# Rotary embedding inside the query and key projections, block-wise neighbourhood attention, and padded rows left out of the expert gathers

## The diff under test

- The four rotary stages go. ScalarE now copies each projected tile out of PSUM with the halves of a head swapped, and VectorE multiplies PSUM by the cosine, the copy by a sine that carries the sign, and adds, while TensorE makes the next tile. The projections for the differential layer and the second half of the retention use a new stage class, `RopeLinear`.
- Retention queries are made for the 512 latent tokens alone.
- Neighbourhood attention works on blocks of 8 grid rows by 16 grid columns. Queries, keys and values of the latent tokens are put in block order (by GpSimd's copies of H, and as ScalarE takes queries and keys). A query block scores its own block and its neighbours, 256 or 384 keys in place of 512, and the context. One step takes two heads, weighs one head's probabilities on VectorE and the other's on GpSimd, and the steps are three deep; the transposes pass through one PSUM bank in up to three chunks.
- In the experts, places without a token get an index beyond 511, and the gather skips them; those rows keep what lay there.

The diff, cut to its core:

```diff
-    def __init__(self, k, w, rhs, dst, sets, kt=KD, t0=0):
+    def __init__(self, k, w, rhs, dst, sets, kt=KD, t0=0, blocked=None, scale=(1.0,) * 8, spans=((LAT, CTX),) * 8,
+                 rope=None):
         self.k, self.w, self.rhs, self.dst, self.sets, self.t0, self.kt = k, w, rhs, dst, sets, t0, kt
-        self.spans = (LAT, CTX)
+        self.blocked, self.scale, self.spans, self.rope = blocked, scale, spans, rope
...
-                for s, (o, w) in enumerate(self.spans):
+                for s, (o, w) in enumerate(self.spans[t]):
...
-            for s, (o, w) in enumerate(self.spans):
-                a = act.copy(self.dst[:, t, o:o + w], k.ps[:, 2 * s + t % 2, 0:w])
-            a.then_inc(k.sig("out_taken").sem, 1)
+            for s, (o, w) in reversed(list(enumerate(self.spans[t]))):
+                out, src = self.dst[:, t, o:o + w], k.ps[:, 2 * s + t % 2, 0:w]
+                if self.rope is not None and s == 0:
+                    self.rope.turn(act, t, src)
+                    continue
+                if self.blocked is not None and s == 0:
+                    out = out.rearrange("p (b r c) -> p r b c", b=LTT, r=8)
+                    src = src.rearrange("p (r b c) -> p r b c", r=8, b=LTT)
+                a = act.activation(out, src, ACT.Copy, scale=self.scale[t])
+            if self.rope is None:
+                a.then_inc(k.sig("out_taken").sem, 1)
...
-        for s in self.sets:
-            s.finish(dve)
+        for t in range(8):
+            if self.rope is not None:
+                self.rope.apply(dve, t, self.k.ps[:, t % 2, :], self.dst[:, t, 0:T], self.k.sig("out_taken").sem)
+            if self.TURN[t] is not None:
+                self.sets[self.TURN[t]].finish(dve)
+    def gpsimd(self, pool):
+        if self.rope is not None:
+            self.rope.gpsimd(pool)
+        if self.blocked is None:
+            return
+        for c in range(KD):
+            pool.tensor_copy(self.blocked[:, c, :].rearrange("p (b r c) -> p b r c", b=LTT, r=8),
+                             self.k.H[:, c, 0:T].rearrange("p (r b c) -> p b r c", r=8, b=LTT))
...
+                x = self.lat if t < LTT else k.H
                 for c in range(KD):
                     mm = pe.matmul(k.ps[:, 4 + n % 4, :].rearrange("p (a b) -> p a b", a=4),
-                                   lhsT=k.H[:, c, t * P:(t + 1) * P],
+                                   lhsT=x[:, c, t * P:(t + 1) * P],
...
+    def scores_of(self, i, e):
+        q = self.its[i][1]
+        w = self.width(q)
+        o = (i % 2) * 3 * 512
+        lo = (512 - w, 768)[e] if w else (512, 1024)[e]
+        return self.k.ps.rearrange("p a b -> p (a b)")[:, o + lo:o + lo + w + L]
...
+        load(0)
+        load(1)
+        pool.wait_ge(k.sig("stage_data").sem, self.data + 16)
+        for q in range(LTT):
+            mask(0, q)
+        for i, (hp, q) in enumerate(self.its):
+            pool.wait_ge(k.sig("recip_ready").sem, self.r_rdy + i + 1)
+            p = self.p[:, i % 3, 1, 0:self.tiles(q) * P]
+            pool.tensor_scalar(p, p, self.st[:, i % 8, 5:6], None, ALU.mult).then_inc(k.sig("second_probs_ready").sem, 1)
+            if q < LTT and hp < 3:
+                mask(hp + 1, q)
+            if q == LTT and hp + 2 < 4:
+                load(hp + 2)
+    def tensor(self, pe):
+        k = self.k
+        n = len(self.its)
+        def scores(i):
+            hp, q = self.its[i]
+            w = self.width(q)
             if i >= 2:
...
+                pe.wait_ge(k.sig("exp_ready").sem, self.e_rdy + i - 1)
+            def part(e, lo, hi, at):
+                return pe.matmul(self.scores_of(i, e)[:, at:at + hi - lo],
+                                 lhsT=self.QK[e * 64:e * 64 + 64, hp, q * P:(q + 1) * P],
+                                 rhs=self.QK[e * 64:e * 64 + 64, 4 + hp, lo:hi], start=True, stop=True)
+            if w == 0:
+                part(0, T, N, 0)
+                part(1, T, N, 0).then_inc(k.sig("scores_ready").sem, 1)
+                return
+            lo, hi = self.blocks(q)
+            part(0, T, N, w).then_inc(k.sig("context_scored").sem, 1)
+            part(0, lo * P, hi * P, 0)
+            part(1, lo * P, hi * P, L)
+            pe.wait_ge(k.sig("context_scored").sem, self.cx + LTT * hp + q + 1)
+            part(1, T, N, 0).then_inc(k.sig("scores_ready").sem, 1)
+        def turn(i, c):
+            hp, q = self.its[i]
+            if c >= len(self.chunks[i]):
+                return
+            if c == 0:
+                pe.wait_ge(k.sig("probs_ready").sem, self.p_rdy + i + 1)
+                pe.wait_ge(k.sig("second_probs_ready").sem, self.p2_rdy + i + 1)
+            m = self.chunk0[i] + c
+            if m >= 1:
+                pe.wait_ge(k.sig("turned_taken").sem, self.t_tak + m)
+            nt = self.tiles(q)
+            for s, j in enumerate(self.chunks[i][c]):
+                mm = pe.transpose(k.ps[:, 6, s * P:(s + 1) * P], self.p[:, i % 3, j // nt, (j % nt) * P:(j % nt + 1) * P],
                                   k.c("ident"))
             mm.then_inc(k.sig("turned_ready").sem, 1)
...
+        def out(i, part):
+            hp, q = self.its[i]
+            nt = self.tiles(q)
+            cut = (nt + 1) // 2
+            if part == 0:
+                pe.wait_ge(k.sig("turned_taken").sem, self.t_tak + self.chunk0[i + 1])
+                if i >= 1:
+                    pe.wait_ge(k.sig("heads_taken").sem, self.o_tak + i)
+            for j in range(0, cut) if part == 0 else range(cut, nt):
+                for e in range(2):
+                    h, t = 2 * hp + e, self.keys(q, e)[j]
+                    mm = pe.matmul(k.ps[e * 64:e * 64 + 64, 7, 0:P], lhsT=self.V[:, t, h * 64:(h + 1) * 64],
+                                   rhs=self.pt[:, i % 2, (e * nt + j) * P:(e * nt + j + 1) * P],
+                                   start=j == 0, stop=j == nt - 1)
+            if part == 1:
+                mm.then_inc(k.sig("heads_ready").sem, 1)
         scores(0)
...
+        for i in range(n + 3):
+            if 2 <= i < n + 2:
+                turn(i - 2, 0)
+            if i >= 3:
+                out(i - 3, 0)
+            if 2 <= i < n + 2:
+                turn(i - 2, 1)
             if i + 1 < n:
                 scores(i + 1)
...
+            if 2 <= i < n + 2:
+                turn(i - 2, 2)
+            if i >= 3:
+                out(i - 3, 1)
...
+        def largest(i):
+            hp, q = self.its[i]
+            w, st = self.width(q), self.st[:, i % 8, :]
             dve.wait_ge(k.sig("scores_ready").sem, self.s_rdy + i + 1)
...
+            o = (i % 2) * 3
+            if w:
+                dve.wait_ge(k.sig("bias_masked").sem, self.masked + LTT * hp + q + 1)
+                for e in range(2):
+                    s = self.scores_of(i, e)[:, (0, L)[e]:(w, L + w)[e]]
+                    a = dve.tensor_tensor(s, s, self.bm[q][:, e, :], ALU.add)
+                a.then_inc(k.dve.count(), 1)
+                dve.wait_ge(k.dve.sem, k.dve.value())
+                both = k.ps.rearrange("p a b -> p (a b)")[:, o * 512 + 512 - w:o * 512 + 1024 + w]\
+                    .rearrange("p (a b) -> p a b", a=2)
+            else:
+                both = k.ps[:, o + 1:o + 3, 0:L]
+            dve.tensor_reduce(st[:, 0:2], both, AX.X, ALU.max, negate=True).then_inc(k.sig("max_ready").sem, 1)
...
+        for i in range(n + 1):
+            if i < n:
+                largest(i)
+            if i >= 1:
+                weigh(i - 1)
+    def scalar(self, act):
+        k = self.k
         n = len(self.its)
...
+        def exps(i):
+            hp, q = self.its[i]
             st = self.st[:, i % 8, :]
             act.wait_ge(k.sig("max_ready").sem, self.m_rdy + i + 1)
...
+            if i >= 3:
+                act.wait_ge(k.sig("turned_ready").sem, self.t_rdy + self.chunk0[i - 2])
+            for e in range(2):
+                a = act.activation(self.p[:, i % 3, e, 0:self.tiles(q) * P], self.scores_of(i, e), ACT.Exp,
+                                   bias=st[:, e:e + 1], accum_out=st[:, 2 + e:3 + e])
+            a.then_inc(k.sig("exp_ready").sem, 1)
+        def turn(i, c):
+            if c >= len(self.chunks[i]):
+                return
+            act.wait_ge(k.sig("turned_ready").sem, self.t_rdy + self.chunk0[i] + c + 1)
+            if c == 0 and i >= 2:
                 act.wait_ge(k.sig("heads_ready").sem, self.o_rdy + i - 1)
...
+class Rope:
+    def __init__(self, k, dram, half, cos, off, n, scale=1.0):
+        self.k, self.dram, self.half, self.cos, self.scale = k, dram, half, cos, scale
...
+    def turn(self, act, n, src):
+        k, h = self.k, self.half
+        if n >= 2:
+            act.wait_ge(k.sig("rotated_added").sem, self.done + n - 1)
+        for p in range(0, P, h):
+            o = p + h if p // h % 2 == 0 else p - h
+            a = act.activation(self.turned[o:o + h, n % 2, :], src[p:p + h, :], ACT.Copy, scale=self.scale)
```

(160 more changed lines are left out.)

135 lines of the change are left out of this document (45 added, 90 removed).

## The computation

```
hybrid layer:     neighbourhood attention, 8 heads of 64. A latent query sees latent keys whose
                  grid column lies in its window of 16 (plus a relative bias), and all 256 context
                  keys. A context query sees the context keys.
retention layer:  q, k = rope(h @ w_q), rope(h @ w_k); rope turns latent tokens alone (head size 128).
                  The output is needed for latent tokens alone.
differential:     q, k = rope(h @ w_q), rope(h @ w_k), head size 64; q of latent tokens alone.
rope(x):          x * cos + turn(x) * sin; turn swaps the halves of a head and negates one.
experts:          512 tokens x 8 experts = 4096 rows, sorted by expert; each expert's rows are
                  padded to blocks of 128.
```

## Where the time went without the edit

| | before |
|---|---|
| median time of 3 runs | 5358.55 us (5353.62 to 5374.47) |
| time of the profiled execution | 5338.49 us |
| its span | 5336.6 us |
| PE busy | 4601.7 us (86%) |
| DVE, ACT, POOL busy | 1373.5, 904.6, 290.3 us |
| DMA moved | 608.52 MB, mean 114 GB/s |
| granted TensorE clock, mean share of full speed | 0.93 |

### Its profile

How to read it: one execution, slowest core, us unless ns; L and a number is a source line. 1 busy time by engine, 2 the same in 40 slices (tenths; PEclk the granted TensorE clock), 3 DMA queues, 4 the chain that set the end, 5 groups by cost and what they waited for, 6 DMA issues and landing times. The chain is left out here.

```text
span 5336.6 us, 37571 instructions
## 1 busy us (share of the span) xinstructions
PE 4601.7 (86%) x13404; PEld 2303.2 (43%) x13404; DVE 1373.5 (26%) x2472; ACT 904.6 (17%) x1691; POOL 290.3 (5%) x373
## 2 busy tenths in 40 slices
PE   6989799999789988979988886888889789988984
PEld 3445355555443433434434354333334444444442
DVE  1055333310311123043211245444410221111114
ACT  1023111100101011021101053233210111111110
POOL 0010100000100000000000031000000011111113
PEclk8989899999899998989999897888899899999996
DMA  5211311123131011212221060000112168888885
GB/s 222 95 39 55 114 51 51 50 77 137 63 119 41 32 37 43 76 51 75 73 69 52 31 256 32 16 24 20 36 59 71 52 240 320 318 311 312 310 317 215
DMA packets 138945, 608.52 MB, mean 114 GB/s; under 512 B 14464, under 2 KB 16512, under 8 KB 111952
## 3 DMA queue, kind: packets, MB, share of 16 engines
q1 hardware_dynamic: 103056, 472.02, 25.4%
q0 software_dynamic: 25696, 98.25, 5.1%
q10 hardware_dynamic: 10080, 36.70, 1.7%
HBM read 532.47 MB, written 74.45 MB: 114 GB/s over the span
## 5 line engine op out<-in xcount | busy, mean ns | idle before, releaser
L683 PE MATMUL ps<-arena 128*128 128x512 f32 (+1 forms) x2624 | 929.2, 517 | 26.4 <-POOLq L2379 23.0
L494 PE MATMUL ps<-arena 128*128 128x512 f32 (+1 forms) x1760 | 696.1, 557 | 36.7 <-DVEq L2379 22.5
L683 PEld LDWEIGHTS ps<-arena 128*128 128x128 f32 x2624 | 500.7, 191 | 456.4 <-issue 425.4
L2083 PE MATMUL ps<-arena 128*128 128x512 f32 x1120 | 522.7, 620 | 91.3 <-DMA arena<-w_gate_up 89.2
L584 PE MATMUL ps<-arena 128*128 128x512 f32 (+1 forms) x1472 | 487.3, 491 | 35.1 <-ACTq L2379 23.6
L494 PEld LDWEIGHTS ps<-arena 128*128 128x128 f32 x1760 | 335.3, 191 | 397.9 <-issue 349.3
L584 PEld LDWEIGHTS ps<-arena 128*128 128x128 f32 x1472 | 278.5, 191 | 250.7 <-issue 192.5
L2083 PEld LDWEIGHTS ps<-arena 128*128 128x128 f32 x1120 | 215.2, 197 | 355.9 <-issue 328.0
L634 PE MATMUL ps<-arena 128*128 128x512 f32 x768 | 338.0, 603 | 11.7 <-DVEq L2379 10.0
L1243 PE MATMUL ps<-arena 128*128 128x512 f32 x640 | 277.3, 595 | 9.1 <-POOLq L2379 6.8
L2095 PE MATMUL ps<-arena 128*128 128x512 f32 x560 | 252.0, 592 | 1.0 <-DVE arena L2190 1.0
(11 more groups left out here) (274 smaller groups left out, 3899.3 us busy)
## 6 DMA issues: line engine op xcount, KB each, us to landing
arena<-w_gate_up SPq DMA_DIRECT2D x140, 1024.0 KB
arena<-ada SPq DMA_DIRECT2D x144, 512.0 KB, 5.8
arena<-w_down SPq DMA_DIRECT2D x70, 1024.0 KB, 8.9
arena<-ffn_in SPq DMA_DIRECT2D x88, 512.0 KB, 3.6
y_rows<-arena ACTq DMA_DIRECT2D x70, 512.0 KB, 9.4
y_rows<-arena POOLq DMA_DIRECT2D x8, 4096.0 KB, 47.4
arena<-ffn_out SPq DMA_DIRECT2D x32, 512.0 KB, 3.6
arena<-ret_qk SPq DMA_DIRECT2D x16, 512.0 KB, 4.9
```

Source lines behind the costliest of these rows:

```text
L494: mm = pe.matmul(k.ps[:, 2 * s + t % 2, 0:w], lhsT=k.ring[:, u % SLOTS, (c % 8) * P:(c % 8 + 1) * P], rhs=self.rhs[:, c, o:o + w], start=c ...
L683: mm = pe.matmul(k.ps[:, 2 * s + j % 2, 0:w], lhsT=k.ring[:, u % SLOTS, c * P:(c + 1) * P], rhs=k.H[:, c, o:o + w], start=c == 0, stop=c = ...
L2083: mm = pe.matmul(k.ps[:, p, :], lhsT=m.xT[:, p, c, :], rhs=m.WG[:, p, c, :], start=c == 0, stop=c == KD - 1)
```

## On the chip

Run time went down by 3.6%.

The changed kernel took 5165.86 us (median of 4 runs, 5149.72 to 5176.05) against 5356.09 us before: a ratio of 0.9637, with a 95% interval of 0.9602 to 0.9673.

What follows compares the result with a forecast made beforehand. Nearly every stage was taken as bound by TensorE, the experts by weight transfers. Gains of 97 us (rotary and queries), 30 (attention) and 45 (experts) sum to 172 us, giving 5187 us, between 5130 and 5255.

Steps and rivals of the forecast that it cites:

- Rotary stages and queries: Four rotary stages dropped, gain about 70 us, and context columns dropped from retention queries, 27 us; together 97 us.
- Neighbourhood attention: Attention stage: TensorE's work falls to 0.79 with the key tiles; stage from 167 to 137 us, a gain of 30.
- The waits that were counted: Attention stage: longer chains and ScalarE's large share leave waits, so 137 us are counted where TensorE's work is about 121.
- Experts: Expert gathers: 20 MB of padded rows not moved, 64 us at 310 GB/s, mostly showing in the weight wait; gain 45.

## Afterwards

### Why the prediction came out right, and where it was wrong

The kernel got 190 us faster (5356.1 to 5165.9 us) where 172 were forecast. In the traces 93.4 us come from the rotary embedding and the dropped queries, 69.5 from the neighbourhood attention and 5.5 from the experts. The three make 168 us, the difference of the two traced executions (170). That the forecast total came near is luck: the attention gave 39.5 us more than its term and the experts 39.5 less.

*Rotary stages and queries (97 forecast, 93.4 measured): right.* Four stages were to go, with about 4 us of each left at the end of its projection, and 64 products with the context queries. A rotary stage held TensorE for 21.6 us; inside the projection, 3.8 us are left of it at the end of a retention projection, 4.6 and 5.0 us in the differential layer, where ScalarE copies four quarters of a tile in place of two halves (2.39 and 1.20 us). The 64 products that went with the context queries are worth 29.0 us at the 0.453 us that one takes (two records of 0.226); by that price, which no run tested, the rotary part is the other 64.

*Neighbourhood attention (30 forecast, 69.5 measured): the term was mis-sized.* The step that failed is that TensorE's time falls by the number of key tiles alone, to 0.79 (about 121 us), and that new waits take a part back. It was busy for 85.3 us. The stage itself had been misread: the 167 us were a window that starts 14 us late and ends 5 us late, and the stage took 175.9. The fall by the keys is there: with all keys put back the stage took 135.5 us against 106.4, 29.1 us more, at a lower granted clock (0.86 against 0.92).

What was missed is the step of two heads, worth the other 40.4 us: with all keys TensorE was busy for 108.7 us on as many records as the 157.8 of before. The value products of two heads write different halves of PSUM's partitions, and while they stand close together they overlap: 0.085 us a record against 0.139 before. With the two heads' products moved to opposite ends of the step they took 0.135 again, TensorE was busy for 103.4 us in place of 85.3, and the stage took 118.0 us. So 18 of the 36 us by which the busy time was missed are this overlap. The score products of two heads overlap too: 256 context columns of two heads took 0.70 us, as those of one head did before, and the score groups came to 40.9 us where 0.79 of their 71.9 would be 56.5; that is read from the traces alone. The nearness of the value products accounts for 11.6 us in the final form and, by busy time with all keys (62.1 to 37.5 us), for up to 25 of the 40. The rest, shorter score groups (71.9 to 61.3 us busy) and the deeper pipeline, was not separated by a run. The waits that were counted did come: the forecast left TensorE 16 us of idle time (121 of 137), and it had 21.2, after 18.1 before.

*Experts (45 forecast, 5.5 in the traces): the step failed that turned bytes left out into time.* The 20 MB of padded rows were priced at 64 us of transfer time, most of which was to show as a shorter wait for weights. The skip did take 20 MB away (the part moved 279.0 MB in place of 298.8), and skipped rows are nearly free: with every row skipped the experts took 881.1 us, with no gathers 874.4. But moving only the 4096 rows of tokens took 966.1 us, and with the padded ones gathered again, all 8960, it was 976.3: the skip alone is worth 10.2 us. The experts before the change, which gather the same 8960, took 971.6; no run explains these 4.7 us. The tokens of a block stand on its first partitions, 4096/70 or 58.5 of 128 in the mean, and the skip empties the others. With the same 4096 rows spread over all partitions the experts took 920.6 us, with the wait before the gate products at 53.6 us in place of 78.4 and the down weights landing in 6.1 us in place of 8.3. So the gathers delay the weights by where their rows crowd, and the skip thinned out the other places. Whether the partition does it or the order of the rows, which changes with it, no run tells. The Trainium skill, DMA: Bandwidth & Descriptors, The descriptor swizzle, has each DMA engine write eight fixed partitions of a 128-partition transfer, engines 0 to 7 the lower half; the runs agree with that (45.5 us by the placement of the rows), but no trace here shows a single engine. Spread rows with the skip against all rows, 976.3 to 920.6 us, are 56 us, near the 64 that the bytes had promised.

*Part of a wait's cost lies behind it, in the clock.* The gathers cost more than the waits that they cause: without them the gate products waited 51.0 us less for weights (76.2 to 25.2) and took 33.8 us less themselves (532.1 to 498.3). In the trace after, the 16 records of a block took 8.84 us behind a wait of 2.27 us and 7.04 us behind none; the first ones started 0.86 us apart and not 0.43. The granted clock was 1.00 in the wait itself; just after TensorE had begun again it was 0.50, its lower level of 1.2 GHz, and for the last records 1.00 again. The granted clock of the part was 0.96 before, 0.95 after, and 0.98 without gathers; the share that is missing, about 48 us of 966.1 against 17 of 874.4, is an estimate of what the clock took, and the difference is near the 33.8 us. From before to after the products grew from 522.7 to 532.1 us though their wait fell from 91.3 to 78.4. That is not the skip's doing: with the padded rows gathered again the wait was 90.0 us and the products still took 529.2. What else of the change makes them longer, no run shows.

What stays open: by timed runs the skip may be worth more than the traces' 10 us (the medians with and without it are 18.6 us apart, the ratios to before, 0.9637 and 0.9718, 43 us with an uncertainty of some 28); and why 8960 reads of one row (944.3 us) cost less than as many with the tokens' rows among them (976.3).

### What to carry to other kernels

Price small products by the busy time of their group over its count, and ask which of them can overlap: two heads that fill different halves of the array, issued side by side, took 0.085 us a record where one head alone took 0.139. Before counting bytes saved in a transfer, ask where the rest still crowds; spreading the same rows was worth over four times what leaving out half of the rows was (45.5 against 10.2 us). Where TensorE idles for some two microseconds in a step, count the slower records behind the wait too: without the gathers the products got 33.8 us shorter beside 51.0 us of waiting.

### What the runs showed of the hardware that was not expected

- Value products of two heads still overlapped in groups of two products each (8 records in 0.67 us), less in groups of three (12 in 1.15 us, 0.88 alternating), and not across transposes and scores (0.135 us a record).
- An indirect gather whose 128 indices are all out of range costs next to nothing: 881.1 us for 70 blocks against 874.4 with none.
- Gathers of 4096 rows of 4 KB, 16.8 of the 279.0 MB that the experts move, held them up by 85.0 us when the rows stood on the first partitions, and by 39.5 when they were spread (920.6 against 881.1 with every row skipped).
- Score products of two heads, which read different halves of the partitions, took 0.70 us for 256 columns each, the time of one head's.
